# A mixer's projections: gate tiles read before the short convolution, three squares placed between activations

### What is the reference?

```python
def second_block(x, w_norm_mix, w_mix_in, w_sconv, w_gdn_conv, gdn_a_log, gdn_dt_bias, w_gdn_norm,
              w_mix_out, w_norm_ffn, w_ffn_up, w_ffn_conv, w_ffn_down, w_norm_final):
...
        h = rmsnorm_2(x, w_norm_mix[l])
        proj = h @ w_mix_in[l]
        (sc_b, sc_c, sc_h, gq, gk, gv, gz, ga, gb, sq, sk, sv) = split_columns(proj)

        y_sc = sc_b * causal_dwconv(sc_c * sc_h, w_sconv[l])

        qkv = jax.nn.silu(causal_dwconv(jnp.concatenate([gq, gk, gv], axis=-1), w_gdn_conv[l]))
        gq, gk, gv = jnp.split(qkv, 3, axis=-1)
...
        o = gated_delta_rule_chunked(l2norm(heads(gq)), l2norm(heads(gk)), heads(gv), g, beta)
        o = rmsnorm_2(o, w_gdn_norm[l]) * jax.nn.silu(heads(gz).astype(f32))
...
        y_sb = stick_breaking_attention(sb_heads(sq), sb_heads(sk), sb_heads(sv)).reshape(Bsz, L, SB_WIDTH)

        x = x + jnp.concatenate([y_sc, y_gdn, y_sb], axis=-1) @ w_mix_out[l]
```

### What was edited?

On VectorE, the last split before them and the read-outs of tiles 25 to 28 are placed ahead of the short convolution. On ScalarE, the squares of norms 5, 6 and 7 are taken between two activations of the convolution's results (the ninth and the tenth); the five others stay where all eight were. The order of norms starts with 5, 6, 7, 4 instead of 4, 5, 6, 7, on all engines. The amount of work is the same.

```diff
-    NORMS = (4, 5, 6, 7, 0, 1, 2, 3)
+    NORMS = (5, 6, 7, 4, 0, 1, 2, 3)
...
             dve.tensor_tensor(k.bexp[:, :, :], k.beta[:, :, :], expG[:, :, :], ALU.mult)
+            split_lo(k, dve, first + 27)
+            dve.wait_ge(k.tile_free.sem, k.tile_free.at(25))
+            for t in range(25, 29):
+                freed(dve.tensor_tensor(k.zT[:, t - 25, :], full(t), k.rstd[:, :], ALU.mult))
             short = VEC_ROWS["w_sconv_2"]
             for i in range(2):
                 y = k.scc[:, i, :]
                 L(dve.tensor_scalar(y, k.prod[:, i, 2:514], k.vec(short + 4 + i), None, ALU.mult))
                 L(dve.scalar_tensor_tensor(y, k.prod[:, i, 1:513], k.vec(short + 2 + i), y, ALU.mult, ALU.add))
                 L(dve.scalar_tensor_tensor(y, k.prod[:, i, 0:512], k.vec(short + i), y, ALU.mult, ALU.add))
-            split_lo(k, dve, first + 27)
-            dve.wait_ge(k.tile_free.sem, k.tile_free.at(25))
-            for t in range(25, 29):
-                freed(dve.tensor_tensor(k.zT[:, t - 25, :], full(t), k.rstd[:, :], ALU.mult))
...
             split_hi(k, act, first + 23)
-            for n in range(8, 11):
+            silu(8)
+            act.wait_ge(silu_done, 8)
+            act.wait_ge(k.tile_full.sem, k.tile_full.at(16))
+            for n in NORMS[0:3]:
+                act.activation(rs[:, n, :], k.qkv[:, n, :], ACT.Square).then_inc(sq_done, 1)
+            for n in range(9, 11):
                 silu(n)
...
             act.wait_ge(silu_done, 12)
-            for n in NORMS:
+            for n in NORMS[3:8]:
                 act.activation(rs[:, n, :], k.qkv[:, n, :], ACT.Square).then_inc(sq_done, 1)
```

### What does the profiler show before the change?

The page is one execution under the profiler, slowest core; times in us unless marked ns, Lnnn a source line. Parts: engine busy times, 40 slices in busy tenths (PEclk is TensorE's granted clock), DMA queues, the critical chain, the costliest instruction groups (busy, mean ns, idle before and its releaser), DMA issues. The chain is left out here.

```text
span 2025.4 us, 27255 instructions
## 1 busy us (share of the span) xinstructions
PE 1950.2 (96%) x10481; PEld 1590.7 (79%) x10481; DVE 1122.7 (55%) x1628; ACT 736.2 (36%) x1150; POOL 180.3 (9%) x178
## 2 busy tenths in 40 slices
PE   7999999999999998999999999999989999999998
PEld 7788688888788876578888788888777688888786
DVE  6435456556535547736655633667554467777532
ACT  7442542222334436624222232435433342222323
POOL 2201020000002004401000000200231020000001
PEclk9999999999999999999999999999998999999999
DMA  6311123332323520023233233322100223323221
GB/s 234 125 45 43 58 89 93 104 95 91 104 94 89 147 62 1 1 84 115 84 107 100 83 104 93 95 70 87 42 2 2 74 83 102 106 83 103 94 83 42
DMA packets 135495, 167.73 MB, mean 83 GB/s; under 512 B 28354, under 2 KB 102631, under 8 KB 135399
## 3 DMA queue, kind: packets, MB, share of 16 engines
q1 hardware_dynamic: 135219, 166.37, 26.6%
q10 hardware_dynamic: 180, 0.05, 0.0%
HBM read 164.29 MB, written 2.10 MB: 82 GB/s over the span
## 5 line engine op out<-in xcount | busy, mean ns | idle before, releaser
L195 PE MATMUL bank<-h_hi,w_hi 128*128 128x512 f32 x2192 | 861.2, 393 | 23.2 <-DVE h_lo L423 6.8
L196 PE MATMUL bank<-h_lo,w_hi 128*128 128x512 f32 x2192 | 856.3, 391 | 0.0
L197 PE MATMUL bank<-h_hi,w_lo 128*128 128x512 f32 x2192 | 856.0, 390 | 0.0
L142 DVE TENSOR_TENSOR w_lo<-raw,w_hi 128x1024 fp32r<-128x1024 f32 x274 | 334.6, 1236 | 582.3 <-ACT w_hi L136 581.8
L195 PEld LDWEIGHTS bank<-h_hi,w_hi 128*128 128x128 f32 x2192 | 413.4, 189 | 118.8 <-issue 13.0
L136 ACT CAST w_hi<-raw 128x1024 fp32r<-128x1024 f32 x274 | 284.4, 1047 | 597.8 <-PE bank L195 586.9
L197 PEld LDWEIGHTS bank<-h_hi,w_lo 128*128 128x128 f32 x2192 | 413.5, 189 | 87.0
L196 PEld LDWEIGHTS bank<-h_lo,w_hi 128*128 128x128 f32 x2192 | 413.3, 189 | 85.8 <-issue 1.4
L1501 ACT ACTIVATE scratch<-scratch 128x512 f32<-128x512 f32 x66 | 41.8, 633 | 250.2 <-DVE scratch L1565 250.2
L323 POOL TENSOR_TENSOR tail<-keep 128x512 f32<-128x512 f32 x7 | 9.6, 1377 | 1233.8 <-ACT keep L307 1216.8
L1564 DVE SCALAR_TENSOR_TENSOR scratch<-keep,vecs,scratch 128x512 f32<-128x512 f32 x88 | 66.2, 752 | 10.2 <-DVE scratch L1563 1.2
(11 more groups left out here) (464 smaller groups left out, 1867.3 us busy)
## 6 DMA issues: line engine op xcount, KB each, us to landing
raw<-in_w_up SPq DMA_DIRECT2D x176, 256.0 KB, 3.0
raw<-in_w_down SPq DMA_DIRECT2D x44, 512.0 KB, 3.2
raw<-in_w_ffn_up SPq DMA_DIRECT2D x88, 256.0 KB, 3.3
raw<-in_w_mix_in SPq DMA_DIRECT2D x24, 512.0 KB, 3.8
raw<-in_w_ffn_down SPq DMA_DIRECT2D x22, 512.0 KB, 3.4
raw<-in_w_mem_kv SPq DMA_DIRECT2D x16, 512.0 KB, 5.0
raw<-in_a_w_in SPq DMA_DIRECT2D x16, 512.0 KB, 3.7
raw<-in_a_w_out SPq DMA_DIRECT2D x8, 512.0 KB, 4.6
```

The costliest lines, as they stand in the source:

```text
L142: dve.tensor_tensor(k.w_lo[n % RING][:, :], k.raw[n % RING][:, :], k.w_hi[n % RING][:, :].bitcast(F32), ALU.subtract)\
L195: a = pe.matmul(out, sh, mh, start=first, stop=False)
L196: pe.matmul(out, sh, ml, start=False, stop=False)
L197: c = pe.matmul(out, sl, mh, start=False, stop=last)
```

### How fast was the old version?

| what | value |
|---|---|
| median of 3 runs | 2025.94 us (2025.46 to 2027.24) |
| profiled execution: its time | 2027.15 us |
| its span in the trace | 2025.4 us |
| PE busy | 1950.2 us, 96% of the span |
| DVE busy | 1122.7 us, 55% |
| ACT busy | 736.2 us, 36% |
| POOL busy | 180.3 us, 9% |

### What was predicted before the run?

TensorE was taken to bound the kernel where the change acts. Idle time of 2.49 us plus (5.19 - 3.59) us of slow sums made 4.1 us, so 2025.9 - 4.1 = 2021.8 us, range 2020.2 to 2024.2.

### What happened to the run time?

New time over old: 0.9962, so close to no change.

| what | before | with the change |
|---|---|---|
| median | 2025.94 us (2025.22 to 2027.65, 5 runs) | 2018.84 us (2014.45 to 2021.82, 5 runs) |
| ratio | | 0.9962, 95% interval 0.9947 to 0.9978 |
| profiled execution: time, span | 2027.15, 2025.4 us | 2021.82, 2020.1 us |
| PE, DVE, ACT busy | 1950.2, 1122.7, 736.2 us | 1946.4, 1122.2, 736.4 us |

The median falls by 7.1 us (0.35%). The ratio, which is taken over all the runs, makes it 0.38%, with 0.22 to 0.53% as the interval. The profiled execution was the slowest of its five.

The account below looks back on a forecast made before the run.

Parts of the forecast that it names:

- TensorE waits for the read-out of the first gate tile, and the new order ends that: At the fifth sum of squares, TensorE's 2.49 us wait for VectorE to read the first gate tile's bank goes.
- The clock falls because of the idle time, and the low clock costs 1.6 us: In the last four sums, 5.19 us instead of 3.59 at clock 0.70 after the idle time; that fall goes too.
- the two terms, 2.49 and 1.6 us: Around the fifth sum: TensorE's idle time, 2.49 us, plus slower last four sums, 5.19 - 3.59, together 4.1 us.
- The three moved squares cost nothing, and add little: On ScalarE, squares of 1.6 us fit into a 2.85 us wait; weight casts come up to 1.6 us earlier, adding little.
- the way to a slower kernel that was feared: Squares delay the next activation 1.6 us, banks free late, TensorE loses another 1.6 us to the clock: 2029.1 us; slower 0.05.
- The rest of the kernel follows unchanged, 4.1 us earlier: After the sums, the last projection group starts 4.1 us earlier than 1435.85 and the rest of the kernel follows.

### Why the prediction missed

The prediction said 2021.8 us with a range of 2020.2 to 2024.2; 2018.84 was measured. The main cause of the outcome is that VectorE reads out the gate tiles 5.8 us earlier against TensorE's sums, which takes away TensorE's idle time of 2.49 us and the low clock behind it, worth 4.25 us in the trace; and that, with the kernel timed otherwise from there on, the clock is low for less time in the untouched stage behind it, the mixer's core, worth 2.51 us. With the read-outs moved alone the kernel took 2018.19 us, so this half alone brings all of the gain. The step that failed is that the rest of the kernel would follow unchanged.

- **TensorE waits for the read-out of the first gate tile, and the new order ends that.** Right. The stretch from the first sum to the last projection group went from 18.18 to 13.93 us, without a gap. Forecast were 4.1 us, measured 4.25. The read-outs were forecast to start some 1.2 us behind the first sum without the help of the moved squares, and with the read-outs moved alone they started 1.16 us behind it.
- **The clock falls because of the idle time, and the low clock costs 1.6 us.** The cause is right: with the gap filled by repeated sums, and the wait kept, the clock stayed at 1.00. But the two terms, 2.49 and 1.6 us, don't add up just so. Without the low clock alone only 0.48 us were won, since a second chain ended hardly earlier: read-outs, the gates' activations, a table load, and ScalarE's reading of the sums' banks, for which TensorE then waited 0.74 us. The sum came out because early read-outs move that chain forward as well. ScalarE's reading began 9.79 us behind the first sum in the kernel before, the same with the gap filled, and 4.04 us behind it with the change. That the sum came out was luck, as this chain was not looked at.
- **The three moved squares cost nothing, and add little.** Right for the change as a whole, as its 2018.84 us are not below the 2018.19 us of the read-outs moved alone. The idle time of 2.85 us before the next activation shrank to 1.29, so the way to a slower kernel that was feared, a convolution held back by the squares, was not taken. Moved alone, the squares are worth nearly as much as the whole, 2019.3 against 2026.5 us. They bring the casts 1.5 us forward, that shortens the gap from 2.49 to 0.94 us, and behind so short a gap the clock did not fall.
- **The rest of the kernel follows unchanged, 4.1 us earlier.** This step failed. The prediction put at nothing what a shift does to the stages behind, and it was 2.51 us in the core stage. That stage, with the same instructions and the same idle times of 4.8 and 2.4 us, took 129.95 instead of 132.46 us. The granted clock behind those idle times went from 0.72 to 0.84 and from 0.72 to 1.00, and TensorE's busy time for the same matmuls from 115.74 to 113.31 us. It is no accident of one execution, as second traces of both kernels gave 132.46 and 129.95 again. Nor does it grow with the gain in the projections: with 1.7 us of work added to the change the core stage took 128.96 us, and with the gap filled in the kernel before 132.9. In the profiled executions of before and after, the 4.25 and 2.51 us are all of the difference behind the first sum to within 0.1 us. An idle time of 2.44 us was followed by a clock of 0.72 in the one kernel, and one of 2.45 us at the same place by 1.00 in the other. The Trainium skill, TensorE: Matmul & The Clock Gate, Part 1: The HAM clock gate, says that the clock follows a window that runs freely, so that the moment at which the clock changes depends on where in it the first matmul lands. The two clocks behind 2.44 and 2.45 us, 0.72 and 1.00, agree with that, though no run here shows the window itself. The same section calls the outcome variable from run to run. In the core stage the second traces show no such variation, to 0.03 us, and the measurement decides. Ahead of the edited stage the traces do show it: an idle time of 2.97 us near 870 us was followed by a clock of 0.66 in one trace of the change and of 1.00 in the other.
- **The range.** It allowed 1.6 us below the sum, which counts 4.1 us of gain as if nothing else could move. The kernel before shows low clocks behind idle times downstream of the change (0.72 behind 4.81 us and 0.72 behind 2.44 us), and each was a term that a shift could change.

Open: the two stages give 6.8 us, the medians 7.1, and 8.6 when both kernels were run once more (2026.87 against 2018.28 us). What the traces of these two kernels differ by beyond the two stages lies ahead of them, in code that the edit does not touch. The first sum starts at 1417.67 and 1417.20 us in the two traces of before and at 1418.72 with the gap filled. It starts at 1419.13 and 1416.08 us in the two of the change, at 1415.50 with the read-outs alone, at 1415.75 with the squares alone and at 1418.24 with two sums more. About half of the 3.05 us between the two traces of the change comes from one place. From the idle time of 2.97 us near 870 us to the first sum it is 547.5 to 547.6 us in five of the eight traces, in which the clock fell behind that idle time (both of before among them), and 545.98 us in three, in which it did not (one of the change, the read-outs alone, the squares alone). Whether the edited kernels meet the faster case more often, and so owe part of their medians to it, can't be told from eight traces. Nor does the spread tell: the change spread over 7.4 us in five runs and 4.0 in four, the kernel before over 2.4 in five, 3.8 in ten and 4.7 in twenty. Why the clock comes out better in the core stage for some timings can't be forecast from these runs, only that it came out the same in two traces of a kernel.

### What carries over to other kernels?

Where VectorE has several independent pieces of work, put first what frees a bank of PSUM that TensorE will want, by the moment at which TensorE wants it. Price a gap with the clock behind it, but look for the next chain that ends just behind the gap: without the slow clock alone, 1.6 us of faster matmuls were worth 0.5 us. When a kernel has idle times of TensorE downstream, a shift of some microseconds can change how long the clock is low behind each, and a range should leave room for it; two traces of each kernel help to tell that from chance.

### What was not expected of the hardware?

An idle time of 2.4 to 2.5 us of TensorE is followed by a stretch at the lower level of the clock in one kernel and not in another: 2.49 us near 1421 us in the kernel before (clock 0.70 behind it), 2.44 us near 1517 us there (0.72), and 2.45 us at the same place of the changed kernel (1.00). One of 0.94 us, with the squares moved alone, had no such stretch in its one trace. The outcomes in the core stage came out the same in a second trace of each kernel. Ahead of the edited stage they did not. Near 870 us the same instructions, behind the same idle time of 2.97 us, met a clock of 0.66 in one trace of the change:

```profile
871.58:876.58 5.00, 5.00 (x15) 3.98 (x16) 0.00 (x0) 0.00 (x0) 0.00 (x0) 0.66 0.68 176
```

and of 1.00 in the other, where the same 5 us hold 22 matmuls instead of 15:

```profile
870.10:875.10 5.00, 5.00 (x22) 4.13 (x23) 0.00 (x0) 0.00 (x0) 0.00 (x0) 1.00 0.70 180
```
